# Norm sums over partitions: one plain fp32 product, or two products of a rounded sum and its remainder

## The edit

The halved sum of squares is rounded to fp32r on VectorE (`hi`) and the remainder (`lo`) is made by a subtraction. Both are written over the tile of squares (`hi` over its second half, `lo` over the sum). The partition sum is then two fp32r products of the same matrix of ones with `hi` and `lo`, accumulated in the same bank. The ones are no longer part of the constants that are loaded, but written by GpSimd once into an fp32r tile, and TensorE waits for them ahead of the first sum. The places of all other tiles stay the same. Declarations are left out below.

```diff
@@ -55,8 +55,8 @@
 UP_ROWS = LR_ROWS + 1
-C_IDENT, C_ONES, C_HALF, C_WIN, C_FREQ = 0, 128, 256, 384, 640
-N_CONST = 641
+C_IDENT, C_HALF, C_WIN, C_FREQ = 0, 128, 256, 512
+N_CONST = 513
 PARAMS = [("mix_norm_g", 8), ("moba_out_g", 4), ("diff_subln_g", 1), ("cross_norm_g", 8), ("mem_norm_g", 8),
@@ -226,8 +226,11 @@
         P2 = parts_at("p2_both", B_AT + DISTANCE)
+        SQ_AT = place["at"]
         sq = sb("sq", [2, 2 * T])
         sq_sum = sb("sq_sum", [2 * T])
+        sq_r = at("sq_r", SQ_AT, [2 * T], F32R)
+        sq_sum_r = at("sq_sum_r", SQ_AT + 4 * 4 * T, [2 * T], F32R)
         mean_sq = sb("mean_sq", [2 * T])
         rough = sb("rough", [2 * T])
         newton = sb("newton", [2 * T])
@@ -709,11 +715,16 @@
                 if final and to_x:
                     fill(3, None, None, x_ready)
-            def norm_sum(squares=SQUARES, bank=STAT):
+            def sum_of(to, total, first=True):
+
+                mm(to, ones_r[:], total[:, SUM_HI], first, False)
+                return mm(to, ones_r[:], total[:, SUM_LO], False, True)
+
+            def norm_sum(total=sq_sum_r, bank=STAT):
                 pe.wait_ge(sq_total, count.next(sq_total))
                 acquire(bank)
-                fill(bank, mm(D[bank][:, 0:T], ones, squares[0][:, 0:T]), full_dve, mean_done)
+                fill(bank, sum_of(D[bank][:, 0:T], total), full_dve, mean_done)
             def gated_chunk(j, jm):
@@ -746,6 +757,7 @@
                     fill(0, by_distance, full_act, drained_act)
                 if j == 1:
                     pe.wait_ge(got_const, 16)
+                    pe.wait_ge(ones_ready, 1)
                     norm_sum()
                 if j == 2:
                     turn_scale(rstd, 1)
@@ -807,8 +819,8 @@
             chunk_tokens("w_in", 10, IN, 0, between=lambda: score_tiles(qkv, lambda m: qkv[:, 16 + m // 2, :], 12, 0), at_k=3)
             pe.wait_ge(sq_total, count.next(sq_total, 2))
             acquire(1)
-            mm(D[1][:, 0:T], ones, sq[:, 0, 0:T])
-            fill(1, mm(D[1][:, T:2 * T], ones, sq_sum[:, 0:T]), full_dve, mean_done)
+            sum_of(D[1][:, 0:T], sq_r)
+            fill(1, sum_of(D[1][:, T:2 * T], sq_sum_r, False), full_dve, mean_done)
             chunk_tokens("w_in", 11, IN, 1)
             chunk("w_ck", 0, 0, MEM, fresh=True)
             pe.wait_ge(evicted, COUNT["w_in"])
@@ -977,7 +989,7 @@
             for j in range(4):
-                chunk("hy_in", j, j % U, HY, fresh=j == 0, between=lambda: norm_sum(GAIN_SQUARES, 2), at_k=3 if j == 2 else None)
+                chunk("hy_in", j, j % U, HY, fresh=j == 0, between=lambda: norm_sum(gain_sq_r, 2), at_k=3 if j == 2 else None)
                 if j == 1:
                     norm_sum()
             pe.wait_ge(sq_for_pe, count.next(sq_for_pe, 3))
@@ -1837,10 +1849,19 @@
                     if i > 0:
                         add(squares[0], squares[0], squares[i]).then_inc(dve_own, count.one(dve_own))
-            def halve_squares(squares=SQUARES):
+            def halve_squares(squares=SQUARES, total=sq_sum_r):
                 dve.wait_ge(dve_own, count.sent[dve_own])
-                add(squares[0][:, 0:T], squares[0][:, 0:T], squares[0][:, T:2 * T]).then_inc(sq_total, 1)
+                round_sum(squares[0], total)
+
+            def round_sum(squares, rounded):
+
+                total, hi, lo = squares[:, 0:T], rounded[:, SUM_HI], rounded[:, SUM_LO]
+                add(total, total, squares[:, T:2 * T]).then_inc(dve_own, count.one(dve_own))
+                dve.wait_ge(dve_own, count.sent[dve_own])
+                dve.tensor_copy(hi, total).then_inc(dve_own, count.one(dve_own))
+                dve.wait_ge(dve_own, count.sent[dve_own])
+                sub(lo, total, hi.bitcast(F32)).then_inc(sq_total, 1)
             def opening(name):
@@ -2001,7 +2022,7 @@
             dve.wait_ge(att_squared, count.next(att_squared, 2))
             add(sq[:, 0, :], sq[:, 0, :], sq[:, 1, :]).then_inc(dve_own, count.one(dve_own))
             dve.wait_ge(dve_own, count.sent[dve_own])
-            add(sq[:, 0, 0:T], sq[:, 0, 0:T], sq[:, 0, T:2 * T]).then_inc(sq_total, 1)
+            round_sum(sq[:, 0, :], sq_r)
             for t, cols in score_tiles(scores, lambda maps, c: bias_tab[:, 8 + maps.start // 2:8 + maps.stop // 2, c]):
                 negate_max(scores, t, cols)
                 if t == 1:
@@ -2186,7 +2207,7 @@
             dve.memset(hy_conv_in[:, :, 0:2], 0.0).then_inc(dve_own, count.one(dve_own))
             ahead("hy_in", 0, 0)
             add_squares(0, KT // 2, GAIN_SQUARES)
-            halve_squares(GAIN_SQUARES)
+            halve_squares(GAIN_SQUARES, gain_sq_r)
             ahead("hy_in", 1, 1)
             token_norm()
@@ -2657,6 +2678,8 @@
             pool.memset(table[N_BUCKETS:N_BUCKETS + 1, :], MASKED).then_inc(masked_row, count.one(masked_row))
             pool.wait_ge(masked_row, count.sent[masked_row])
+            pool.wait_ge(got_const, 16)
+            pool.tensor_scalar(ones_r[:], ident, 0.0, 1.0, ALU.mult, ALU.add).then_inc(ones_ready, 1)
             pool.wait_ge(x_gated, 1)
             pool.memset(gla_lr[LR_ROWS:UP_ROWS, :], 1.0).then_inc(bias_row, 1)
```

More of the change, by code:

```diff
@@ L241, in program @@
         const = sb("const", [N_CONST])
+        ones_r = sb("ones_r", [P], F32R)
         level_mask = sb("level_mask", [len(LEVELS) + 1, P], U8)
@@ L257, in program @@
         ident = const[:, C_IDENT:C_IDENT + P]
-        ones = const[:, C_ONES:C_ONES + P]
+        ones = ones_r[:].bitcast(F32)
         half_ones = const[:, C_HALF:C_HALF + P]
@@ L297, in program @@
         gain_sq = at("gain_sq", H + 26 * KB, [4, 2 * T])
+        gain_sq_r = at("gain_sq_r", H + 26 * KB, [2 * T], F32R)
         hid_lo = tiles_at("hid_lo", H + MOVED + 22 * KB, FT)
@@ L411, in program @@
             "got_const", "got_par", "got_conv", "got_mem", "got_bias", "got_small", "got_rope", "got_p", "got_gla", "got_swap", "got_kswap"))
-        still_ready = sem("still_ready")
+        still_ready, ones_ready = sem("still_ready"), sem("ones_ready")
         half_done, half_evicted = sem("half_done"), sem("half_evicted")
@@ L489, in program @@
         SQUARES = [sq_sum[:], sq[:, 0, :], sq[:, 1, :], newton[:]]
+        SUM_LO, SUM_HI = slice(0, T), slice(T, 2 * T)
         GAIN_SQUARES = [gain_sq[:, i, :] for i in range(KT // 2)]
@@ L2674, in constants @@
     c[i, C_IDENT + i] = 1.0
-    c[:, C_ONES:C_ONES + P] = 1.0
     c[:, C_HALF:C_HALF + P] = (i[:, None] // 64 == i[None, :] // 64)
```

## The computation

```python
def rms_norm(x, g):
    xf = x.astype(jnp.float32)
    y = xf * lax.rsqrt(jnp.mean(xf * xf, axis=-1, keepdims=True) + EPS)
    return (y * g.astype(jnp.float32)).astype(x.dtype)

# first block
    h = rms_norm(x, mix_norm_g[l])
    proj = jnp.einsum('bsd,de->bse', h, w_in[l])
    ...
    x = x + jnp.einsum('bse,ed->bsd', mixed, w_out[l])
    x = x + memory_cross_attention(x, mem, cross_norm_g[l], mem_norm_g[l], w_cq[l], w_ck[l], w_cv[l], w_co[l])
    x = x + swiglu(x, ffn_norm_g[l], w_gate[l], w_up[l], w_down[l])
    return rms_norm(x, final_norm_g)

# second block
    for i in range(DEPTH_2):
        j = i // 2
        h = _rms_norm(x, mix_norm[i])
        if i % 2 == 0:
            x = x + _attn_conv_mixer(h, cos, sin, hy_w_in[j], hy_q_norm[j], hy_k_norm[j], hy_sinks[j],
                                     hy_conv_w[j], hy_w_out[j])
        else:
            x = x + _gla_mixer(h, gla_w_in[j], gla_w_gate_up[j], gla_gate_bias[j], gla_o_norm[j], gla_w_out[j])
        x = x + _conv_ffn(_rms_norm(x, ffn_norm[i]), ffn_w_up[i], ffn_conv_w[i], ffn_conv_b[i], ffn_w_down[i])
        x = x + _per_layer_embedding(x, p[i], ple_norm[i], ple_w_gate[i], ple_w_proj[i])
    return x
```

## Where the time went without the edit

| | |
|---|---|
| time, median of 3 runs | 1017.77 us (1017.74 to 1018.13) |
| time of the profiled execution | 1018.31 us |
| its span | 1016.3 us |
| TensorE (PE) busy | 1009.4 us, 99% of the span, 8506 matmul records |
| VectorE (DVE) busy | 791.5 us, 78% |
| ScalarE (ACT) busy | 642.7 us, 63% |
| GpSimd (POOL) busy | 3.0 us |
| TensorE idle, by releaser | 1.6 us for `w_lo`, 1.2 us for `still`, 0.2 us for `probs_m_lo` |

### One profiled run, no edit

How to read it: one execution, slowest core, us unless ns; L and a number is a source line. 1 busy time by engine, 2 the same in 40 slices (tenths; PEclk the granted TensorE clock), 3 DMA queues, 4 the chain that set the end, 5 groups by cost and what they waited for, 6 DMA issues and landing times.

```text
span 1016.3 us, 21078 instructions
## 1 busy us (share of the span) xinstructions
PE 1009.4 (99%) x8506; PEld 984.1 (97%) x8506; DVE 791.5 (78%) x950; ACT 642.7 (63%) x886; POOL 3.0 (0%) x9
## 2 busy tenths in 40 slices
PE   8999999999999999999999999999999999999998
PEld 7898999899999999999999999999899999999998
DVE  6879876686666756999887777798986788777787
ACT  7667655565454446677786657676746677656673
POOL 0000000000000000000000000010000000000000
PEclk9999999999999999999999999999999999999999
DMA  9842554355555564634655555454442556555541
GB/s 345 272 184 77 214 183 151 124 182 197 178 201 198 181 242 139 219 131 166 211 203 209 191 191 206 166 193 166 166 166 84 202 213 208 196 191 202 197 150 68
DMA packets 30687, 186.99 MB, mean 184 GB/s; under 512 B 3746, under 2 KB 6659, under 8 KB 8996
## 3 DMA queue, kind: packets, MB, share of 16 engines
q1 hardware_dynamic: 29908, 185.02, 51.6%
q10 hardware_dynamic: 720, 1.11, 0.4%
HBM read 183.99 MB, written 1.34 MB: 182 GB/s over the span
## 4 chain that ended last, share of the span: by engine, by line
PE 98%; DMA 1%; DVE 0%; ACT 0%; SPq 0%; issue 0%
PE g L604 65%; PE d L604 32%; PE d L607 1%; DMA raw<-weights 1%; PE g L607 0%; DVE co_both L1772 0%; DVE w_lo L1772 0%; ACT co_both L1212 0%; ACT w_hi L1212 0%; DVE probs_m_lo L1772 0%; DVE x L1769 0%; DVE ple_mul L1766 0%; SPq L528 0%; SPq L525 0%; ACT ple_sig L1212 0%
## 5 line engine op out<-in xcount | busy, mean ns | idle before, releaser
L1772 DVE TENSOR_TENSOR w_lo<-raw,w_hi 128x2048 fp32r<-128x2048 f32 (+2 forms) x176 | 389.3, 2216 | 89.8 <-ACT w_hi L1212 89.3
L1212 ACT ACTIVATE w_hi<-raw 128x2048 fp32r<-128x2048 f32 (+1 forms) x174 | 326.2, 1878 | 142.2 <-PE g L604 84.3
L604 PE MATMUL g<-f_both,w_hi 128*128 128x256 f32 x1408 | 240.8, 275 | 0.0
L604 PEld LDWEIGHTS g<-f_both,w_hi 128*128 128x128 f32 x1408 | 212.2, 188 | 0.1
L604 PE MATMUL g<-f_both,w_lo 128*128 128x256 f32 x704 | 193.6, 275 | 0.0
L604 PE MATMUL d<-hid_hi,w_hi 128*128 (+1 forms) x528 | 145.2, 275 | 0.0
L604 PE MATMUL d<-hid_lo,w_hi 128*128 (+1 forms) x528 | 145.2, 275 | 0.0
L604 PE MATMUL d<-hid_hi,w_lo 128*128 (+1 forms) x528 | 145.2, 275 | 0.0
L604 PEld LDWEIGHTS g<-f_both,w_lo 128*128 128x128 f32 x704 | 132.2, 188 | 0.0
L604 PE MATMUL g<-x_both,w_hi 128*128 128x256 f32 x704 | 120.0, 275 | 0.0
L604 PEld LDWEIGHTS g<-x_both,w_hi 128*128 128x128 f32 x704 | 106.3, 188 | 0.1
(11 more groups left out here) (370 smaller groups left out, 1939.0 us busy)
## 6 DMA issues: line engine op xcount, KB each, us to landing
raw<-weights SPq DMA_DIRECT2D x168, 1024.0 KB, 4.8
bias_tab<-bias_dram SPq DMA_DIRECT2D x8, 192.0 KB, 7.4
x<-x_t ACTq DMA_DIRECT2D x4, 256.0 KB, 5.6
raw<-weights SPq DMA_DIRECT2D x4, 256.0 KB, 6.8
raw<-weights SPq DMA_DIRECT2D x2, 512.0 KB, 7.5
mem_t<-mem_t SPq DMA_DIRECT2D x1, 1024.0 KB, 8.8
out<-x SPq DMA_DIRECT2D x3, 256.0 KB, 2.2
hy_swap<-hy_qk SPq DMA_DIRECT2D x4, 128.0 KB, 6.1
```

What stands on the lines that cost most here:

```text
L604: return pe.matmul(out, lhsT, rhs, start=start, stop=stop, skip_group_check=True)
L1212: return act.activation(out, in_, func, **kw)
L1772: return dve.tensor_tensor(out, a, b, ALU.subtract)
```

## Timing with the edit

Change in run time: +0.20%.

The kernel became slower: 1020.00 us (median of 26 runs, 1019.37 to 1020.77) against 1017.92 us before (26 runs). The ratio is 1.0020, 95% interval 1.0014 to 1.0026. The profiled execution took 1020.07 us with a span of 1018.0 us, 1.7 more than before. The medians differ by more, 2.1, since the profiled execution before, 1018.31 us, lay 0.4 above its median.

What follows compares the result with a forecast made beforehand. TensorE, holding 98% of the chain of waits, was taken to set the end. Twelve sums saving 3.1 us, less a 0.8 us wait, gave a net gain of 2.3 us and 1015.5 us, between 1014.5 and 1016.9.

Steps and rivals of the forecast that it cites:

- the rest of the added work would vanish in the lead of two weight chunks: VectorE's added copy and subtraction, beyond the one charged wait of 0.8 us, should cost TensorE nothing, weights being prepared ahead.
- The gain of a sum: At each of twelve sums on TensorE, two products at 0.23 us replace a plain one at 0.49: 0.26 saved, 3.1 together.
- The wait that was charged: Second sum before the hybrid block: operand comes at 413.0 to 413.2, TensorE arrives at 412.30; 0.8 us charged.
- the strongest way to a slower kernel: VectorE's added 0.8 us reaches TensorE at five more sums or weight remainders: some 4 us, about 1019; slower: 0.04.

## Afterwards

### Why the prediction was wrong

**The main cause.** The kernel became 2.1 us slower (1017.92 to 1020.00) because the rounding copy and the subtraction, 0.29 and 0.43 us on VectorE, delay what TensorE needs later in stretches where VectorE has no idle time that takes them up. With this VectorE work alone, and the plain fp32 product kept, the kernel took 1020.95 us; with the two products alone, without the work on VectorE, 1016.77; before, 1018.01 in the same series. With the change only at the seven sums behind which TensorE had no new wait it took 1016.83, at the five others 1020.81.

**The step that failed: that the rest of the added work would vanish in the lead of two weight chunks.** The prediction put this work at no cost, since VectorE's part of the weights is made two chunks ahead of TensorE. It looked for the delay at the sums themselves, found one sum with too little time in hand, and took all else as covered. At the sums this was right, yet three waits elsewhere cost about 1.2, 1.0 and 0.8 us. VectorE takes its work in order, and its next product need not be weights: behind the attention's sum come the softmax and the value tile `v_tok`, which was ready 0.09 us before TensorE wanted it, 18 us after VectorE's part of the sum. It now came 0.85 us later, and TensorE stood 0.98. In the hybrid block the delay of two such pairs went on through VectorE's maxima and ScalarE's exponentials, and TensorE stood 0.94 us at the transposes, 45 us behind the second sum's operand. Ahead of the gated linear attention TensorE stood 0.66 us for a weight remainder: before, the chunk's `w_lo`, queued on VectorE behind the gate's work, had been ready 0.06 us ahead of TensorE. Two chunks ahead is where the program issues this work, not how early it ends.

**How the profile showed it before.** TensorE busy for 99% and almost without waits was read as slack on VectorE. A just-in-time operand leaves no wait on matmuls either. The weight loads of the kernel before gave two places away: the one at 457 us had been held by 0.16 us for ScalarE's copy, and the one behind the first sum, at 20 us, by 0.24 us for a weight remainder:

```profile
20.67 0.30 PEld L604 LDWEIGHTS g<-in_both,w_hi 128*128 128x128 f32 x2 [0.24 <-DVE w_lo L1772]
```

There the longer plain product had merely filled time in which the next products could not start, so the first sum had nothing to give. The other places show in the trace before only when an operand's end is set against TensorE's start, as with the 0.09 us of `v_tok`.

**The gain of a sum: mechanism right, size off.** Predicted were 0.26 us a sum, 3.1 in all; measured were about 0.20 a sum, at eleven of twelve with the two products alone; even this would have given 2.2 instead of 3.1. The prediction charged the plain product with 0.49 us, of which 0.45 were the product's own: the distance between the two `w_lo` products around it was 0.79 us, 0.45 over a triple (the three products with one piece of the weights, 0.34 us). The rest were the wider steps of 0.35 us instead of 0.34 in the triples behind a sum. They stayed with the new products too, whose own share was 0.24 (0.58 between the `w_lo` products). The Trainium skill, page "FP8 and Floating Point Precision", section "TensorE Precision Notes", says that a true fp32 product takes four passes through the array; the trace agrees, 0.45 us being four of the 0.113 us steps of the weights' products.

**The wait that was charged.** The prediction charged 0.8 us at the second sum ahead of the hybrid block, since two pairs on VectorE delay its operand; TensorE stood idle for 0.51 us there and began the sum 0.67 later than it could have. The mechanism was right and the size near, though operand and TensorE both came later than forecast (413.42 and 412.80 us instead of 413.0 to 413.2 and 412.30). As the strongest way to a slower kernel the prediction named some 4 us of waits at five more sums or at weight remainders, and gave slower a chance of 0.04. The four late waits sum to about 3.7 us, but only one of them lies at a sum and one at a weight remainder; the two largest are at the transposes of the two attentions.

**Not all of the gain can be had by moving VectorE's work away.** With the two products alone and VectorE's work as before, 0.9 of the 2.2 us were lost again at three of the same places, since TensorE came there before VectorE's operands: the kernel took 1016.77 us, 1.2 less than before.

### What to carry to other kernels

Work added to an engine off the critical path is to be followed along that engine's own order until an idle gap takes it up. A gap in which the engine waits for another that is itself fed by it takes up nothing, as the 0.65 us ahead of the gated linear attention show. Each operand that it delivers on the way is to be compared with the time at which the busy engine wants it, tens of us later if need be. An engine that is 99% busy and shows no waits may be fed just in time; weight loads that are held for a short time can point to such places (0.16 us at one of the four here), and comparing an operand's end with TensorE's start shows the others. A trade between engines can be made place by place: here the same edit gained 1.2 us at seven sums and lost 2.8 at five.

### What was not expected of the hardware

Behind a sum the triples of weight products step at 0.35 us instead of 0.34 for three or four triples. This was so with the plain product and with the two of the weights' kind, so it does not come from the plain kind. It does not need a sum either: behind the four products that stand between the triples at 703.22 us in the trace before (the gate's narrow weights, `gla_wlr_both`), triples start at 703.92, 704.27, 704.62 and 704.98. What it comes from was not tested.
